# An input projection in three fp32r products, its first tiles on unnormalized x, and a position table loaded unflipped

## The diff under test

Twenty-two of the 26 tiles of each layer are made of three fp32r products: ScalarE writes the high part of a sheet, VectorE the low part in the ring itself, and h is split likewise. The first four tiles stay fp32 and take x times the gain (xg, made by VectorE in the first layer and by GpSimd in the second); their results are multiplied by the reciprocal root afterwards. The first gate and up pair of the dense part does the same. The product of the norm lies between these tiles. The bias row is written 128 times to DRAM, and the table is read from there with a stride that needs no flip, once per layer, after the gates of the last branch, since the split weights lie in its place. The first sheet of the first layer is loaded ahead of the other constants.

```diff
+RAW = 4
+RAW_BANK = (0, 1, 4, 6)
+NSPLIT = 26
...
+            sp.dma_start(slot[:, 0, 0], a["w_mix"][0][:, 0]).then_inc(s["first_sheet_in"], 16)
...
+                    def gained(name, number, gain, k):
+
+                        pool.wait_ge(s[name], number)
+                        nc.gpsimd.tensor_scalar(xg[:, k], x[:, k], pv_(gain, k), None, ALU.mult).then_inc(s["xg_made"], 1)
+
+                    for k in range(KD):
+                        gained("out_added", k + 1, "norm_ffn", k)
                     low(1, 1)
...
+                    pool.wait_ge(s["pvec_in"], 16 * 2)
+                    for k in range(KD):
+                        gained("ffn_added", KD * (C0 - 1) + k + 1, "norm_mix", k)
...
+                    pool.dma_start(rel_rows_dram.ap().rearrange("h (p c) -> h p c", p=P),
+                                   arena[0:8, 0:RELW].unsqueeze(1).to_broadcast([8, P, RELW])).then_inc(s["table_in"], 16)
...
+                pool.wait_ge(s["ga_full"], KD * (l + 1))
+                for hh in range(8):
+
+                    pool.dma_start(T_rel[:, hh, :], bass.AP(rel_rows_dram, hh * P * RELW + P - 1, [[RELW - 1, P], [1, JW]])) \
+                        .then_inc(s["table_in"], 16)
...
+            def split_tile(l, key, bank, signal):
+
+                at = SHEET_AT[key]
+                count = (NSPLIT - RAW) * l + at - RAW + 1
+                out = ps[:, bank, 0:T]
+                hi = wi_hi[:, at % 4].rearrange("p (k c) -> p k c", k=KD)
+                lo = slot_r[:, (44 * l + at // 3) % RING, at % 3].rearrange("p (k c) -> p k c", k=KD)
+                pe.wait_ge(s["wihi_made"], count)
+
+                def high_low():
+                    for k in range(KD):
+                        if at == RAW:
+                            pe.wait_ge(s["h_lo_made"], 2 * KD * l + k + 1)
+                        z = mm(out, hi[:, k, :], hn_lo[:, k], start=False, stop=(at == RAW and k == KD - 1))
+                    return z
+
+                for k in range(KD):
+                    if at == RAW:
+                        pe.wait_ge(s["h_hi_made"], 2 * KD * l + k + 1)
+                    i = mm(out, hi[:, k, :], hn_hi[:, k], start=(k == 0), stop=False)
+                    if k == 0:
+                        free_upto(i, l, at)
+                if at > RAW:
+                    high_low()
+                pe.wait_ge(s["wilo_made"], count)
+                for k in range(KD):
+                    i = mm(out, lo[:, k, :], hn_hi[:, k], start=False, stop=(at > RAW and k == KD - 1))
+                if at == RAW:
+                    i = high_low()
+                i.then_inc(s[signal], 1)
+
             def in_tiles(l, t0, t1):
                 for t in range(t0, t1):
-                    if t >= 2:
-                        pe.wait_ge(s["in_made"], 18 * l + t - 1)
-                    col_tile(l, ("in", t), t % 2, "in_full", h_waits=(t == 0))
+                    if t < RAW:
+                        col_tile(l, ("in", t), RAW_BANK[t], "in_full", xg, each=(None, "xg_made")[t == 0],
+                                 between=(lambda: norm_mean(5)) if t == 1 else None)
+                        continue
+                    if t == RAW:
+                        pe.wait_ge(s["raw_made"], RAW * l + 2)
+                    elif t == RAW + 1:
+                        pe.wait_ge(s["raw_made"], RAW * l + 2)
+                    else:
+                        pe.wait_ge(s["in_made"], 14 * l + t - RAW - 1)
+                    split_tile(l, ("in", t), t % 2, "in_full")
...
+                    split_tile(l, ("gate", LAST, d), d % 2, "ga_full")
...
-            def flip_table():
-
-                pe.wait_ge(s["table_in"], 16 * 9)
-                for hh in range(8):
-                    if hh >= 4:
-                        pe.wait_ge(s["flip_made"], hh - 3)
-                    mm(ps[:, 2 + hh % 4, :], c_("flip", 128), T_rel[:, hh, :], start=True, stop=True) \
-                        .then_inc(s["flip_full"], 1)
-                pe.wait_ge(s["flip_made"], 8)
...
+                def raw_gu():
+
+                    pe.wait_ge(*ring_full_at(MIX))
+                    for k in range(KD):
+                        if k == KD // 2:
+                            norm_mean(5)
+                        pe.wait_ge(s["xg_made"], n("xg_made"))
+                        for q in range(2):
+                            z = mm(ps[:, 6 + q, 0:T], slot[:, MIX % RING, q, 128 * k:128 * k + 128], xg[:, k],
+                                   start=(k == 0), stop=(k == KD - 1))
+                    z.then_inc(s["gu_full"], 1)
...
-                first_gu()
-                for c in range(3):
+                raw_gu()
+                second_gu()
+                down(0, 0, True)
...
             for l in range(L):
                 freed[0] = 0
-                norm_mean(0)
-                if l:
-                    keep_busy(7, 8)
-                if l == 0:
-                    keep_running(12)
-
-                in_tiles(l, 0, 2)
+                in_tiles(l, 0, RAW)
                 if l == 0:
                     rel_rows()
+                in_tiles(l, RAW, 10)
...
+            def sheet_high(l, at):
+
+                act.wait_ge(*ring_full_at(44 * l + at // 3))
+                if at >= RAW + 4:
+                    old = at - 4
+                    if old < 18:
+                        act.wait_ge(s["in_full"], 18 * l + old + 1)
+                    else:
+                        act.wait_ge(s["ga_full"], KD * l + old - 18 + 1)
+                fn(wi_hi[:, at % 4], slot[:, (44 * l + at // 3) % RING, at % 3], ACT.Copy).then_inc(s["wihi_made"], 1)
+
+            def h_high(l):
+                for k in range(KD):
+                    act.wait_ge(s["h_made"], 2 * KD * l + k + 1)
+                    fn(hn_hi[:, k], h[:, k], ACT.Copy).then_inc(s["h_hi_made"], 1)
...
+                n("in_full", RAW)
+                sheet_high(l, RAW)
+                h_high(l)
+                for k in range(1, 4):
+                    sheet_high(l, RAW + k)
+                for t in range(RAW, 18):
                     act.wait_ge(s["in_full"], n("in_full"))
                     if dest[t] is not None:
...
+                    sheet_high(l, t + 4)
...
+            def raw_out(l, t):
+                dve.wait_ge(s["in_full"], 18 * l + t + 1)
+                v.tensor_tensor(za[:, t], ps[:, RAW_BANK[t], 0:T], t288, ALU.mult).then_inc(s["raw_made"], 1)
...
+                if raw is not None:
+                    raw_out(raw, 0)
+                    raw_out(raw, 1)
...
+                if raw is not None:
+                    sheet_low(raw, RAW)
+                if raw is not None:
+                    for k in range(KD):
+                        dve.wait_ge(s["h_hi_made"], 2 * KD * raw + k + 1)
+                        v.tensor_tensor(hn_lo[:, k], h[:, k], hn_hi[:, k].bitcast(F32), ALU.subtract) \
+                            .then_inc(s["h_lo_made"], 1)
+                        if k == 0:
+                            raw_out(raw, 2)
+                        if k == 4:
+                            raw_out(raw, 3)
+
+            def sheet_low(l, *which):
+                for at in which:
+                    dve.wait_ge(s["wihi_made"], (NSPLIT - RAW) * l + at - RAW + 1)
+                    place = (44 * l + at // 3) % RING
+                    v.tensor_tensor(slot_r[:, place, at % 3], slot[:, place, at % 3], wi_hi[:, at % 4].bitcast(F32),
+                                    ALU.subtract).then_inc(s["wilo_made"], 1)
...
+                sheet_low(l, 10, 11, 12, 13)
...
+                sheet_low(l, 14)
...
+                sheet_low(l, 15, 16)
...
+                sheet_low(l, 17)
...
+                sheet_low(l, 18)
...
+                sheet_low(l, 23)
+                dve.wait_ge(s["root_made"], n("root_made"))
+                v.reciprocal(rstd[:, 0:3], rstd[:, 0:3])
+                sheet_low(l, 24)
+                pool_out()
+                then(v.reciprocal(rstd[:, 3:6], rstd[:, 3:6]))
+                sheet_low(l, 25)
...
+                dve.wait_ge(s["gu_full"], 1)
+                v.tensor_tensor(dsg[:, 0], ps[:, 6, 0:T], t288, ALU.mult).then_inc(s["gate_scaled"], 1)
+                v.tensor_tensor(dhT[:, 0], ps[:, 7, 0:T], t288, ALU.mult).then_inc(s["up_scaled"], 1)
...
+                    for k in range(KD):
+                        v.tensor_scalar(xg[:, k], x[:, k], pv_("norm_mix", k), None, ALU.mult).then_inc(s["xg_made"], 1)
...
+                sheet_low(l, 5, 6, 7, 8, 9)
                 time_shift(l)
                 rwkv_vectors(l)
+                sheet_low(l, 19)
                 pooling(l)
-                qk_norm()
-                pool_out()
+                sheet_low(l, 20, 21, 22)
+                qk_norm(l)
```

More of the change, by code:

```diff
@@ L63 @@
 ARENA = 7168
+HLO_AT = 1280
+SETUP_AT = 6516
 PAIRS = C1 // 2
@@ L193, in build @@
                                               ("dense_gate", 2, T, F32), ("dense_hT", 2, T, F32)))
```

(102 more changed lines are left out.)

120 lines of the change are left out of this document (57 added, 63 removed).

## The program it belongs to

```python
def prompt_layer(x, p, l):
    h = rmsnorm(x, p['norm_mix'][l])
    za, zb, zc, zd, zg = split_at(h @ p['w_in'][l], TOP_SIZES)
    ya, a_shift, a_wkv = rwkv_mixer(za, ..., p, l)
    q, k, v, qi, ki, wi = dsa_project(zb, p, l)
    yb = dsa_prompt(q, qi, wi, k, v, ki, p['rel_bias'][:, :B_HEADS])
    yc, c_pool = pool_mixer(zc, ..., p, l)
    qd, kd, vd = swa_project(zd, p, l)
    yd, d_k, d_v = swa_prompt(qd, kd, vd, p['d_sink'][l], p['rel_bias'][:, B_HEADS:])
    x = x + merge_branches((ya, yb, yc, yd), zg, p, l)
    x = x + channel_mix(x, p, l)
...
def channel_mix(x, p, l):
    h = rmsnorm(x, p['norm_ffn'][l])
    j = l // 2
    if l % 2 == 0:
        return swiglu(h, p['f_gate'][j], p['f_up'][j], p['f_down'][j])
    logits = (h @ p['router'][j]).astype(jnp.float32)
    top_v, top_i = lax.top_k(logits, TOP_K)
...
def swiglu(h, wg, wu, wd):
    return (jax.nn.silu(h @ wg) * (h @ wu)) @ wd
```

## The kernel as it stood

| what | value |
|---|---|
| time, median of 3 runs | 2065.1 us (2062.66 to 2065.54) |
| span of the profiled execution | 2063.5 us |
| PE, PEld, DVE, ACT, POOL busy | 2009.5, 1633.6, 1424.0, 1023.1, 140.6 us |
| chain that ended last | PE 93%, DVE 4%, ACT 1%, issue 1% |
| L509 with h, the 26 tiles of both layers | x832, 204.3 us busy |
| L578, the flip products of the table | x16, 7.1 us busy |
| L1451, high part of 128x2048 on ACT | mean 1913 ns |

### Its profile

How to read it: one execution, slowest core, us unless ns; L and a number is a source line. 1 busy time by engine, 2 the same in 40 slices (tenths; PEclk the granted TensorE clock), 3 DMA queues, 4 the chain that set the end, 5 groups by cost and what they waited for, 6 DMA issues and landing times.

```text
span 2063.5 us, 27377 instructions
## 1 busy us (share of the span) xinstructions
PE 2009.5 (97%) x10365; PEld 1633.6 (79%) x10365; DVE 1424.0 (69%) x1777; ACT 1023.1 (50%) x1175; POOL 140.6 (7%) x111
## 2 busy tenths in 40 slices
PE   8999999999998999999999999999999999999998
PEld 7788666699997788676678888888888888888886
DVE  2353357377874453357398888988889898898987
ACT  1321333233331321233177767767677677777765
POOL 2000000244540000000000000000000000000000
PEclk9999999999999999999999999999999999999999
DMA  7311112434443311121469998999989999999995
GB/s 293 130 67 62 67 67 87 170 123 154 168 167 123 129 67 62 67 92 62 154 241 352 354 346 336 367 346 356 346 312 391 344 356 351 348 353 342 357 356 195
DMA packets 61577, 467.33 MB, mean 226 GB/s; under 512 B 7592, under 2 KB 7848, under 8 KB 9744
## 3 DMA queue, kind: packets, MB, share of 16 engines
q1 hardware_dynamic: 58896, 459.86, 58.9%
q0 software_dynamic: 2560, 5.85, 0.8%
HBM read 462.66 MB, written 3.02 MB: 226 GB/s over the span
## 4 chain that ended last, share of the span: by engine, by line
PE 93%; DVE 4%; ACT 1%; issue 1%; DMA 0%; DVEq 0%; SPq 0%; ACTq 0%
PE ps L509 13%; PE ps L1011 10%; PE ps L1006 10%; PE ps L1008 10%; PE ps L656 8%; PE ps L1031 5%; PE ps L1032 5%; PE ps L1037 5%; PE ps L677 3%; PE ps L904 2%; PE ps L901 2%; PE ps L899 2%; PE ps L1019 1%; PE ps L920 1%; PE ps L921 1%; PE ps L922 1%
## 5 line engine op out<-in xcount | busy, mean ns | idle before, releaser
L2010 DVE TENSOR_TENSOR ring_r<-ring,unit_hi 128x2048 fp32r<-128x2048 f32 x288 | 652.8, 2290 | 107.0 <-ACT unit_hi L1451 104.4
L1451 ACT ACTIVATE unit_hi<-ring 128x2048 fp32r<-128x2048 f32 x288 | 542.7, 1913 | 0.0
L1006 PE MATMUL ps<-unit_hi,hg_hi 128*128 128x512 f32 x896 | 248.4, 399 | 0.7 <-ACT hg_hi L1444 0.7
L1008 PE MATMUL ps<-unit_hi,hg_lo 128*128 128x512 f32 x896 | 241.0, 391 | 0.0
L656 PE MATMUL ps<-h,ring 128*128 128x288 f32 x768 | 219.4, 425 | 2.8 <-ACT arena L1270 1.0
L1011 PE MATMUL ps<-ring_r,hg_hi 128*128 128x512 f32 x772 | 211.6, 396 | 1.4 <-DVE ring_r L2010 1.4
L509 PE MATMUL ps<-h,ring 128*128 128x288 f32 x832 | 204.3, 406 | 0.3 <-DVE h L1586 0.3
L1008 PEld LDWEIGHTS ps<-unit_hi,hg_lo 128*128 128x128 f32 x896 | 168.2, 188 | 37.2
L509 PEld LDWEIGHTS ps<-h,ring 128*128 128x128 f32 x832 | 157.7, 190 | 44.8 <-issue 1.6
L1006 PEld LDWEIGHTS ps<-unit_hi,hg_hi 128*128 128x128 f32 x896 | 161.5, 188 | 31.4 <-ACT hg_hi L1444 0.9
L1031 PE MATMUL ps<-unit_hi,h_e_hi 128*128 128x512 f32 x448 | 179.3, 400 | 3.0 <-DVE h_e_lo L2026 3.0
(11 more groups left out here) (413 smaller groups left out, 2765.2 us busy)
## 6 DMA issues: line engine op xcount, KB each, us to landing
ring<-in_w_exp SPq DMA_DIRECT2D x288, 1024.0 KB, 4.8
ring<-in_w_mix SPq DMA_DIRECT2D x44, 1536.0 KB, 6.8
unit<-in_w_exp SPq DMA_DIRECT2D x48, 1024.0 KB, 4.9
ring<-in_w_ffn SPq DMA_DIRECT2D x22, 1536.0 KB, 6.5
rel_table<-rel_row POOLq DMA_DIRECT2D x8, 256.0 KB, 7.3
const<-in_const SPq DMA_DIRECT2D x1, 1186.0 KB, 9.0
x<-in_xT SPq DMA_DIRECT2D x1, 1152.0 KB, 5.2
out_yT<-x SPq DMA_DIRECT2D x4, 288.0 KB, 2.2
```

Of the source, the lines that this page charges most:

```text
L1006: mm(out, hg_hi[:, hp, 4 * w + k, :], hi[:, 512 * k:512 * k + 512], start=(w == 0 and k == 0), stop=False)
L1008: mm(out, hg_lo[:, hp, 4 * w + k, :], hi[:, 512 * k:512 * k + 512], start=False, stop=False)
L1451: fn(unit_hi(q), unit(q), ACT.Copy).then_inc(s["uhi_made"], 1)
L2010: v.tensor_tensor(unit_lo(q), unit(q), unit_hi(q).bitcast(F32), ALU.subtract).then_inc(s["ulo_made"], 1)
```

## Forecast, written ahead of the run

TensorE was taken to set the pace where the change acts. Tiles 30, starts 7 and 4, dense start 3 and flip 5, less waits 6, sum to 43 us saved: 2022 us, between 2011 and 2038.

## Timing with the edit

Run time went down by 1.8%.

The changed kernel takes 2030.45 us (2025.3 to 2031.3) against 2065.32 us (2062.66 to 2066.94) in the same session: 35 us less, a ratio of 0.9824 with a 95% interval of 0.981 to 0.9837. The forecast was 2022 us, with 2011 to 2038 as its range.

What follows compares the result with a forecast made beforehand.

Steps and rivals of the forecast that it cites:

- The price of a tile: TensorE's tiles: a split tile costs 3.2 us and saves 0.67 us; 22 tiles in two layers save about 30 us.
- The earlier starts: First tiles of each layer, with the norm off the path, start earlier: 7 us in the first layer, 4 in the second.
- The dense start: Start of the dense part, on unnormalized x: perhaps 3 us gained, since its fp32 pair is dearer.
- the flip: The table's flip of 7.1 us goes; 5 us counted as gain, since VectorE's head norm ran beside it.
- The waits: At low-rank products, first split tile and long reciprocal before the recurrent blocks: 3 us lost a layer, 6 in all.
- The other side: VectorE, waiting in the recurrent branch, delays 44 low parts by 1.15 us each: 51 us lost, about 2073 us; slower 0.04.

## Review

### Why the prediction was right, and which term was too small

- **The main cause of the outcome.** The kernel became 35 us faster because TensorE, which sets its pace, has less to do and starts sooner. With the 22 tiles of a layer put back to fp32 and all else kept it took 2044.6 us: 21 us come from the first tiles on unnormalized x (with the first sheet loaded first), the start of the dense part and the table without a flip, which no run took apart, and 14 from the split tiles. As delivered, the tiles bring only half of their worth; with two stands of the engines mended (places where an engine waits with nothing to do) the kernel took 2011.6 us, and the tiles brought 15.6 us in the first layer and 15.1 in the second.
- **The price of a tile was right.** The forecast took eight fp32r products as 1.07 us, three of them as 3.2 us against 3.88 us for an fp32 tile, and 30 us for 44 tiles. The changed kernel's trace has 1.07 us wherever nothing waits and the clock is full, and 30.7 us came out when the waits were taken away.
- **The earlier starts were about right.** Forecast were 7 us in the first layer and 4 in the second. With fp32 tiles kept, the stretch of the first layer ended 5.2 us earlier and that of the second was 6.9 us shorter (118.2 to 111.3 us). In the first, 24 matmul records after the start took 8.41 us where 40 later ones took 9.86, so an estimate of 2.5 us is lost there. The changed kernel's trace lists a clock of 1.00 for them. In three kernels of the experiments, in which the table's bias row was moved, the same 24 records took 7.75 to 9.02 us and the trace lists 0.50 for most of the slow part, behind a stand of TensorE of 2.7 to 3.4 us (3.31 us in the changed kernel). The kernel before ran 24 dummy records ahead of its first tiles, which the change took out. So this looks like one more stand with a slow stretch behind it; no run filled it.
- **The dense start and the flip can't be sized.** Forecast were 8 us together. Between the first layer's recurrent block and the last addition to x the changed kernel gained 4.4 us, with fp32 tiles kept 5.8, and the kernels with one or two of the stands mended, with the same instructions there, 5.9 to 11.3. The flip's 7.1 us did go; how long the mixers run at half the clock differs from kernel to kernel and hides the rest.
- **The waits were the term that failed.** The forecast allowed 3 us a layer, 6 in all. It was right to expect one at the low-rank products and some around the vector work at the end (the one that it expected at the first split tile did not come), and as lengths the 6 us are about right: TensorE's waits there last 5.0 us in the first layer and 1.8 in the second. But they cost more than twice that. With two edits that removed them, one more tile in front of the low-rank products and the table's bias row in a place that the pooling doesn't overwrite, the stretch from the first split tile to the recurrent block was 10.8 us shorter in the first layer and 4.8 in the second, 15.6 us, and the kernel 18.8 us faster (2011.6 against 2030.5 us). That is 9.6 us more than the forecast allowed, and more than the 8 us by which it missed. With the sizes measured, tiles 30.7, starts 5.2 and 6.9, dense part and flip 5.8 and waits 15.6, the sum comes to 33 us against the 35 of the times.
- **First half of that error: a stand can cost more than it lasts.** TensorE came to the low-rank products 1.95 us before ScalarE's tanh and sigmoid were done, since its tiles were shorter and ScalarE had a new 1.05 us copy in front of them. Behind the stand the granted clock was 0.50, the lower of the two levels (1.2 GHz), for some 7 us; three products of eight matmuls each that take 3.2 us took 4.8. With one more tile put in front, stand and slow stretch vanished together, and the second layer's stretch was 4.8 us shorter, where the stand itself lasts 1.75 us.
- **Second half: a transfer that nobody had priced.** The table without a flip needs its row 128 times in DRAM, 2560 KB in place of one row. That transfer took 59.4 us to land. The first layer's pooling overwrites the row's place and so waited 8.25 us for it on VectorE, and the low parts of three tiles stood behind the pooling in program order; TensorE waited 1.81 and 0.78 us for such parts. With the row in another place, and the wait put behind the pooling, these waits were gone and the stretch up to the recurrent block was 3.4 us shorter, though its stand at the low-rank products remained. The forecast named no wait for this write. The reload of the table, once per layer, is harmless (4.2 us a piece, long before its use).
- In 42 to 46 us the write was alone but for one packet, and its packets kept 50.2% of the core's 16 DMA engines busy and moved 0.20 MB; at that pace 2560 KB take an estimated 51 us. The page "DMA: Bandwidth & Descriptors" of the Trainium skill says in "Rules for kernel authors" that an outermost dimension smaller than 16 confines a transfer to at most as many engines as it has entries; this write's outermost dimension is the 8 heads, and the trace's half of 16 engines agrees. No run here changed that shape, so what another one would take stays open.
- **The other side** was that each of 44 low parts would come late by its own length, and the time be 2073 us. VectorE kept pace nearly everywhere: TensorE waited for low parts of sheets for 2.6 us in all, and in the second layer not at all before its recurrent block.

### What to carry to other kernels

When one engine's work is made cheaper, go along the program order and ask at each hand-over whether the other engine will now be late; each place where it was just in time becomes a stand. Price a stand of TensorE with the stretch at half clock that can follow it, and look for two stands in a row, since mending one may show nothing until the other is mended too. When a buffer is written out by a larger transfer than before, look at who reuses its place.

### What the runs showed of the hardware that was not expected

- A stand of TensorE of 1.8 to 2.0 us was followed by some 7 to 10 us at a granted clock of 0.50; 2.6 us of dummy matmuls in its place kept the clock at 1.00.
- Such a stretch did not follow each time. A stand of 2.9 to 3.1 us near the end of the dense part was followed by 0.50 (in the changed kernel from 612 to 614 us) in six of the seven kernels, and by 1.00 in the one with one more tile before the low-rank products (609 to 616 us).
- Writing 640 floats of 8 partitions 128 times each to DRAM (2560 KB) took 59.4 us, with half of the 16 DMA engines busy when it was alone; loads of 1536 KB took 13.1 us each by their median in the first 125 us.
- GpSimd needed a median of 1.01 us for one multiplication of 128x288 by a gain per partition, VectorE 0.30 us (2.40 us for eight).
